# Sixteen constant matmuls, squares between key blocks, an earlier flag read and a re-cut last norm in an eight-core encoder step

**Profile.** The page is one execution under the profiler, slowest core; times in us unless marked ns, Lnnn a source line. Parts: engine busy times, 40 slices in busy tenths (PEclk is TensorE's granted clock), DMA queues, the critical chain, the costliest instruction groups (busy, mean ns, idle before and its releaser), DMA issues.

```text
span 418.1 us, 5705 instructions; the slowest of 8 cores (415.6 to 418.1 us)
## 1 busy us (share of the span) xinstructions
PE 402.5 (96%) x1981; PEld 318.6 (76%) x1981; DVE 304.4 (73%) x545; ACT 263.1 (63%) x415; POOL 13.1 (3%) x32
## 2 busy tenths in 40 slices
PE   5999999999999989999999999999999999999992
PEld 5776878888899767777777599788987777777761
DVE  5755648239675899999997457875759999899972
ACT  4865437263855877677776384875667777776652
POOL 3200020000000000000000200000000000000000
PEclk8799999999999999999999999999999999999998
DMA  7999738434738998999999999998799899999911
GB/s 203 321 324 287 239 107 246 143 100 150 253 90 267 297 339 250 333 340 335 343 324 319 345 298 329 337 315 292 238 280 317 293 288 348 332 340 321 269 54 56
DMA packets 32484, 111.48 MB, mean 267 GB/s; under 512 B 3864, under 2 KB 5160, under 8 KB 32448
## 3 DMA queue, kind: packets, MB, share of 16 engines
q1 hardware_dynamic: 30848, 106.25, 79.0%
q0 software_dynamic: 1600, 4.79, 3.7%
HBM read 109.14 MB, written 1.89 MB: 266 GB/s over the span
## 4 chain that ended last, share of the span: by engine, by line
PE 89%; DVE 4%; ACT 3%; DMA 1%; issue 1%; SPq 0%; ACTq 0%; DVEq 0%
PE banks L674 9%; PE banks L723 9%; PE banks L744 8%; PE banks L725 8%; PE banks L724 8%; PE banks L803 6%; PE banks L804 6%; PE banks L805 6%; PE banks L702 3%; PE banks L700 3%; PE banks L701 3%; PE banks L746 2%; PE banks L748 2%; PE banks L747 2%; PE banks L733 2%; ACT whi L1092 2%
## 5 line engine op out<-in xcount | busy, mean ns | idle before, releaser
L1392 DVE TENSOR_TENSOR wlo<-wraw,whi 128x1024 fp32r<-128x1024 f32 x149 | 178.3, 1221 | 40.5 <-ACT whi L1092 37.4
L1092 ACT ACTIVATE whi<-wraw 128x1024 fp32r<-128x1024 f32 x149 | 155.5, 1052 | 67.0 <-PE banks L725 38.3
L723 PE MATMUL banks<-whi,xf 128*128 128x512 f32 x176 | 77.1, 438 | 0.4 <-DVE wlo L1392 0.4
L725 PE MATMUL banks<-whi,xf 128*128 128x512 f32 x176 | 69.8, 396 | 0.0
L724 PE MATMUL banks<-wlo,xf 128*128 128x512 f32 x176 | 69.8, 396 | 0.0
L803 PE MATMUL banks<-whi,xhl 128*128 128x512 f32 x96 | 39.9, 415 | 3.1 <-DVE wlo L1404 3.1
L723 PEld LDWEIGHTS banks<-whi,xf 128*128 128x128 f32 x176 | 33.2, 188 | 11.9 <-issue 5.1
L744 PE MATMUL banks<-wraw,hid 128*128 128x512 f32 x88 | 41.9, 593 | 0.0
L724 PEld LDWEIGHTS banks<-wlo,xf 128*128 128x128 f32 x176 | 33.2, 189 | 10.7 <-issue 3.8
L725 PEld LDWEIGHTS banks<-whi,xf 128*128 128x128 f32 x176 | 33.1, 188 | 8.1
L804 PE MATMUL banks<-wlo,xhl 128*128 128x512 f32 x96 | 39.0, 406 | 0.0
(11 more groups left out here) (242 smaller groups left out, 582.8 us busy)
## 6 DMA issues: line engine op xcount, KB each, us to landing
wraw<-in_up SPq DMA_DIRECT2D x88, 512.0 KB, 8.0
wraw<-in_down SPq DMA_DIRECT2D x44, 512.0 KB, 9.8
wraw<-in_wv SPq DMA_DIRECT2D x8, 512.0 KB, 22.0
wraw<-in_wo SPq DMA_DIRECT2D x8, 512.0 KB, 8.0
wraw<-in_wout SPq DMA_DIRECT2D x8, 512.0 KB, 4.1
wraw<-in_wqb SPq DMA_DIRECT2D x8, 512.0 KB, 11.5
wraw<-in_wka SPq DMA_DIRECT2D x8, 512.0 KB, 12.8
wraw<-in_wva SPq DMA_DIRECT2D x8, 512.0 KB, 9.6
```

The source lines that it names most:

```text
L723: mm(out, xf[:, i, 0, :], hi, start=(i == 0), stop=False)
L725: ins = mm(out, xf[:, i, 1, :], hi, start=False, stop=(i == KT - 1))
L1092: a(whi[:, s % NSP, :], wraw[:, c % NRAW, :], ACT.Copy).then_inc(w_high, 1)
L1392: v.tensor_tensor(wlo[:, s % NSP, :], wraw[:, c % NRAW, :], fb(whi[:, s % NSP, :]), ALU.subtract).then_inc(w_split, 1)
```

**Starting point.**

| | us |
|---|---|
| runs | 418.88, 420.38, 420.41; median 420.38 |
| the profiled execution, its own time | 419.86 |
| its span on the slowest core (core 4) | 418.1 |
| spans of the eight cores | 415.6 to 418.1 |
| TensorE busy | 402.5 (96%) |
| VectorE busy | 304.4 (73%) |
| ScalarE busy | 263.1 (63%) |

**Reference program.**

```python
def trunk(x, ...):
    # layer 0
    x = x + mlstm_layer(x, ...)            # rmsnorm(x) @ w_in -> q, k, v, o, gates
    x = x + conv_ffn(x, ...)               # rmsnorm, up, causal conv of width 3, gelu, gate, down
    kv = rmsnorm(x, g_kv_norm) @ w_kv      # shared keys and values
    # layer 1
    x = x + stick_breaking_attention(rmsnorm(x, g) @ w_sb_q, k_all, v_all) @ w_sb_o
    x = x + conv_ffn(x, ...)
    y = rmsnorm(x, g_final)                # x * rsqrt(mean(x*x) + eps) * g_final
    return y, states, conv rows, k_new, v_new
```

**Modification.** It has six parts, in the order of the kernel.

- `WARM` goes from 12 to 16.
- The load of `gain` is issued by ScalarE as its first instruction instead of by SyncE as its first.
- ScalarE makes the first three squares of the first norm between the key blocks, behind the split of blocks 0, 1 and 2, and VectorE makes the first addition ahead of the fourth split.
- The last norm moves from `run_b` into a function `finish`. ScalarE and VectorE wait for the flag and load it ahead of `finish`, and the branch stays behind it.
- VectorE multiplies the second bank by `gfin` too, ahead of the root's last two steps; ScalarE scales both halves of y, one after the other, and `y_ready` becomes one semaphore.
- GpSimd issues the load of `gfin` once the second bank of queries is free, ahead of the store of v, and no more late in the last feed-forward.

```diff
-WARM = 12
+WARM = 16
...
+            if finish is not None:
+                finish(FAST_RUNS - 1)
             with eng.If(short == 1):
                 for r in range(FAST_RUNS, len(RUNS)):
                     run(r)
+                if finish is not None:
+                    finish(len(RUNS) - 1)
...
-                    if r == 0:
-                        dma.dma_start(gain[:, :], A["par"][:, C_MIXA:C_MIXA + KT]).then_inc(gain_loaded, 16)
...
             for c in range(2):
-                dma.wait_ge(y_ready[c], 1)
+                dma.wait_ge(y_ready, c + 1)
                 dma.dma_start(O["y"][:, c * 512:(c + 1) * 512], y2[:, c * 512:(c + 1) * 512]).then_inc(y_stored, 16)
...
+                def stream_square(m):
+                    if m >= NSQ0:
+                        act.wait_ge(sq0_used, (KT - 1) * n + max(m - NSQ0, 1))
+                    elif n and m == 0:
+                        act.wait_ge(sq0_used, (KT - 1) * n)
+                    a(sq0[:, m % NSQ0, :], xraw[:, m, :], ACT.Square).then_inc(sq0_ready, 1)
...
                     if m in SPLIT_AT:
                         split_until(s0 + SPLIT_AT.index(m) + 1)
+                        stream_square(SPLIT_AT.index(m))
                 split_until(s0 + 4)
-                for m in range(KT):
...
+                for m in range(NSQ0, KT):
+                    stream_square(m)
...
+                for c in range(2):
+                    copied(act, USE[r, "y", c])
                 act.wait_ge(y_root, n + 1)
-                a(y2[:, 0:512], xy[:, 0:512], ACT.Copy, scale=yst[:, 4:5]).then_inc(y_ready[0], 1)
+                for c in range(2):
+                    cols = slice(c * 512, (c + 1) * 512)
+                    a(y2[:, cols], xy[:, cols], ACT.Copy, scale=yst[:, 4:5]).then_inc(y_ready, 1)
...
+            act.dma_start(gain[:, :], A["par"][:, C_MIXA:C_MIXA + KT]).then_inc(gain_loaded, 16)
             act.wait_ge(warm_ready, 1)
...
+                    if m == KT - 1:
+                        add_squares(1)
                 split_until(s0 + 4)
-                for m in range(1, KT):
+                for m in range(2, KT):
                     add_squares(m)
...
+                freed(v.tensor_tensor(xy[:, 512:D], bank(second), gfin[:, 512:D], ALU.mult), second)
                 dve.wait_ge(y_raw, n + 1)
...
-                copied(dve, first)
-                dve.wait_ge(y_root, n + 1)
-                freed(v.scalar_tensor_tensor(out=y2[:, 512:D], in0=bank(second), scalar=yst[:, 4:5], in1=gfin[:, 512:D], op0=ALU.mult,
-                                             op1=ALU.mult), second)
-                copied(dve, second)
-                dve.sem_inc(y_ready[1], 1)
...
                 else:
+                    copied(pool, USE[r - 1, "qb", 1])
+                    last_gain()
                     for c in range(2):
                         copied(pool, USE[r, "va", c])
                     pool.dma_start(O["v"], vv[:, :]).then_inc(k_stored, 16)
-                copied(pool, USE[r, "ob", KT - 1])
-                pool.wait_ge(conv_ready, g_base(r) + LATE)
-                pool.dma_start(gfin[:, :], A["g_final"].broadcast_to([P, D])).then_inc(gfin_loaded, 16)
+                if general:
+                    copied(pool, USE[r, "ob", KT - 1])
+                    last_gain()
```

More of the change, by code:

```diff
@@ L476, in build @@
         flag_ready, y_stat, y_raw, y_root = sem("flag_ready"), sem("y_stat"), sem("y_raw"), sem("y_root")
-        y_ready = [sem(f"y_ready{c}") for c in range(2)]
+        y_ready = sem("y_ready")
         y_squared = sem("y_squared")
@@ L542, in build, with both_paths @@
         block = ctx.enter_context(nc.Block())
-        def both_paths(eng, run):
+        def both_paths(eng, run, finish=None):
             for r in range(FAST_RUNS):
@@ L572, in run @@
                     if r == FAST_RUNS:
-                        for c in range(2):
-                            dma.wait_ge(y_ready[c], 1)
+                        dma.wait_ge(y_ready, 2)
                         dma.wait_ge(k_stored, 2 * 16)
@@ L606, in run @@
                     if r >= FAST_RUNS:
-                        for c in range(2):
-                            dma.wait_ge(y_ready[c], B_NO[r] + 1)
+                        dma.wait_ge(y_ready, 2 * B_NO[r] + 2)
             both_paths(dma, run)
             for c in range(2):
-                dma.wait_ge(y_ready[c], 1)
+                dma.wait_ge(y_ready, c + 1)
                 dma.dma_start(O["y"][:, c * 512:(c + 1) * 512], y2[:, c * 512:(c + 1) * 512]).then_inc(y_stored, 16)
@@ L1353, in run_b, with finish @@
                 ffn(r, 1, s1, FIRST[r] + OFF_FFNB)
+            def finish(r):
+                n = B_NO[r]
                 act.preload_act_table_set(LN_EXP)
@@ L1373, in _ @@
             act.wait_ge(gain_loaded, 16)
-            both_paths(act, run)
+            both_paths(act, run, finish)
         @block.vector
@@ L1826, in _ @@
             dve.wait_ge(gain_loaded, 16)
-            both_paths(dve, run)
+            both_paths(dve, run, finish)
         @block.gpsimd
@@ L1882, in run_a, with last_gain @@
                     pool.dma_start(spill_v[w], vv[:, :]).then_inc(spilled, 16)
+            def last_gain():
+                pool.dma_start(gfin[:, :], A["g_final"].broadcast_to([P, D])).then_inc(gfin_loaded, 16)
             def run_b(r, general):
```

**Forecast.** TensorE, busy 96% of the span, was taken as the bound. With the clock kept, core 2 ends last: 416.7 - 0.35 - 0.3 = 416.05, plus 1.76 around the span is 417.8, plus 0.1 for luck 417.9 us; range 416.9 to 419.6.

**Effect.** Faster: a run takes 0.64% less time than it did.

| | before | after |
|---|---|---|
| median of the runs, us | 419.92 (6 runs, 418.88 to 420.41) | 417.12 (6 runs, 416.47 to 417.77) |
| the profiled execution, us | 419.86 | 417.77 |
| its span, slowest core | 418.1 (core 4) | 416.0 (core 2) |
| mean span of its eight cores | 416.76 | 414.86 |

The ratio is 0.9936, 95% interval 0.9921 to 0.995: faster by 0.64%. The forecast was 417.9 us in 416.9 to 419.6.

A forecast was written before the change was run, and what follows sets the result against it.

The forecast's parts named there:

- The likeliest case: Whole kernel: TensorE's clock stays up at the start and all gains sum; 417.0 to 418.7 us, chance 0.60.
- the allowance for luck: Whole kernel: 0.1 us added to the summed time for luck that remains between cores.
- two terms: Core 2: 0.35 us from loads issued earlier at the start, and 0.3 us from the end of the kernel.
- Part 1: Start: four more constant matmuls keep the clock up; core 4 gains 2.7 us, bounds nothing to 2.7.
- rival (b): Start: a late core still loses the clock, giving spans of 418.3 or 419.8 us; chance 0.25.
- Part 2: Start: gain moved to ScalarE's queue lets SyncE's first loads issue earlier; 0.35 us, bounds 0 and 0.44.
- Its side remark: Start: ScalarE's gain issue ends at 2.5 us, the first x lands at 4.2 or later, so nothing waits.
- Part 3: First norm: squares among key blocks end the additions 0.7 us earlier, removing waits of 0.3 to 0.5 on cores 3, 6, 7.
- about even: First norm, clock up: additions end at 25.4 us and TensorE comes for them at 25.5 or later.
- Part 4: Before the last norm: flag reads hide in waits, ScalarE's 0.46 us and VectorE's 0.54; VectorE branches right behind its last small operation.
- Part 5: Kernel end: ScalarE's two scalings delay SyncE's drain 0.66 us, SyncE becomes last; core 4 gains 0.85, core 1 0.2, core 2 0.3.
- Part 6: Last norm's weights leave GpSimd's queue at about 257 us instead of 388.2; price 0, without cover 1.6 us.

The follow-up runs named there:

- the seven with the changed start: Seven profiles: the changed kernel twice and five follow-up kernels that leave its start alone; the squares' sum starts at 26.66 us on average.
- the constants alone: The kernel before with sixteen constant matmuls instead of twelve, nothing else; ratio 0.999 to the kernel before.
- the last norm's weights late: The changed kernel with the last norm's weights loaded in the last feed-forward again; ratio 0.9945 to the kernel before.
- product behind root: The changed kernel with VectorE's product of y's second half placed behind its last small operation of the root; ratio 0.9941 to the kernel before.
- flag behind: The changed kernel with the flag waited for and read behind the last norm again; ratio 0.9949 to the kernel before.
- y split as before: The changed kernel with VectorE scaling and multiplying y's second half again, ScalarE scaling the first, flag still ahead; ratio 0.9934 to the kernel before.
- branch late: The changed kernel with VectorE's branch held until ScalarE has made the first half of y; ratio 0.9948 to the kernel before.

**Why the prediction was right, point by point.**

The likeliest case, clock kept and a supply-limited core last, is what happened. The profiled execution took 417.77 us against the sum's 417.8 before the allowance for luck, and core 2 was last with 416.0 against 416.05. That closeness is partly chance: on core 2 two terms were too small (the second block came 1.04 us earlier for 0.35, the tail fell by 0.69 for 0.3) and one wait was missing (0.85 for the sum), and they nearly cancel. The median of 417.12 is 0.8 below the forecast and at the lower end of the case's own range.

- **Part 1, the clock: right in mechanism, too simple in value.** With twelve constants 10 of 16 profiled core executions lost the clock near 9 us. With sixteen or more, in twelve profiles of eight cores, 2 of 96 did, and 3 more lost it later, at 14.7 to 17.2 us, each behind a wait of 1.9 to 2.1 us for the second block. The prediction took 2.7 us of core 4 as this part's. Alone the part gave 0.1%, as the squares' sum then held TensorE; in company it spares a core that would lose the clock 1.3 us beside a core that keeps it, and about 0.6 once the waits for weights have come in its place. On core 4 the start of the sum moved by 1.8 us with all parts together (28.60 to 26.78), not by 3.

  The Trainium skill, "TensorE: Matmul & The Clock Gate", Part 1, has 6, 11 or 14 cold matmuls in one kernel from run to run, and the prediction tied its rival (b), a late core that still loses the clock, to that. The traces agree that it is luck with twelve constants, where 10 of 16 lost the clock. With sixteen or more it was 5 of 96, so what ran ahead of the real work changed the odds by far more than luck left as it was.
- **Part 2, earlier loads: right in sign, not resolved in size.** 0.35 us predicted; the profile with gain back on SyncE is 0.26 us later than the average of the seven with the changed start, inside their spread, and its ratio says 0.3%. Its side remark was not right: x was said to land at 4.2 or later with nothing waiting, but on core 4 ScalarE waits for gain itself until 4.38. It costs nothing, since the first product is not on the path.
- **Part 3, the squares: the term was mis-sized.** The prediction took 0.3 to 0.5 us, on cores 3, 6 and 7 alone, and "about even" with the clock up. Undoing it costs 0.4 to 1.0 us of mean start, 0.7 against the average of the seven, and on eight cores rather than three. The reason is in the table: with the clock up TensorE would come for the sum 0.5 to 0.6 us too early on the average core, and up to 1.2. And "about even" missed where the fourth block's weights come late, as on core 2, where 0.85 us of wait remained.
- **Part 4, the flag: hidden as said**, ScalarE's idle time ahead of the first square 0.90 us. Its worth was put at VectorE's branch alone, and it is 0.5 us of tail.
- **Part 5, the tail: last engine right, size wrong.** SyncE's drain is last instead of VectorE's, the root is 0.45 late, the second store 0.67 later against the second square (3.73 for 3.06). But SyncE's drain should have come 0.66 later and came about 0.2 later (6.22 behind the second square on average, 6.03 before), as the stores landed in 2.1 to 2.5 us instead of 2.3 to 3.0. The tail fell by 0.7 to 1.2 us on the eight cores, by 0.7 on cores 1 and 2, for which 0.2 and 0.3 were predicted. The step that failed is the one that took a store's landing time as fixed: it hangs on when the branches are taken.
- **Part 6: right in its price of 0**, wrong in its place, since the second bank of queries is free only at 269.4 us, not at 257. ScalarE's 7.5 us of waits ahead of weight splits in 250 to 290 us are still all for TensorE.

So the mean went: 0.8 us by the tail, where the branches no longer meet the stores, and 0.8 to 1.1 us by the start. Of the start the squares are the part shown best. The earlier loads have a share whose size stays open, and the longer constants did not move the mean measurably; what they do is take most of the late cores away. The slowest core gained a little more than the mean in the two profiles (2.1 against 1.9), as a lost clock has become rare. It is not gone: one core at 418.4 with the constants alone and one at 417.6 with the last norm's weights late show it.

**What to carry to other kernels.**

Where two limits lie close to each other, taking one away shows nothing: test the pair, and read which wait grew when one part is made alone. Compare the mean of a stage over all cores with the slowest core: the first shows what a part is worth, the second which luck sets the time. At the end of a kernel, take far branches ahead of the last stores (0.7 us or more in the changed kernel), or what is gained by issuing the stores earlier is given back in their landing.

**What the runs showed of the hardware.**

**A far branch slows stores that are under way with it.** The same two 256 KB stores, by when VectorE and ScalarE branched (us behind the second square, medians of eight cores; landings are the least and the most of all cores). The last two columns are means: how long the stores' packets ran from first to last, and for how much of it a packet of instructions ran beside them.

| kernel | VectorE's branch | ScalarE's | stores issued | landing | tail | packets run | beside instructions |
|---|---|---|---|---|---|---|---|
| after | 2.11 | 2.41 | 3.11, 3.73 | 2.1 to 2.5 | 6.44 | 1.62 | 0.01 |
| product behind root | 1.74 | 2.52 | 2.66, 3.27 | 2.4 to 3.6 | 6.40 | 2.20 | 0.85 |
| flag behind | 2.68 | 2.91 | 3.11, 3.73 | 2.5 to 3.2 | 6.90 | 2.17 | 0.85 |
| y split as before | 2.88 | 1.92 | 2.66, 3.06 | 2.4 to 3.3 | 6.73 | 2.37 | 0.78 |
| branch late | 3.13 | 2.41 | 3.12, 3.73 | 2.5 to 3.4 | 7.37 | 2.56 | 1.07 |
| before | 3.47 | 2.41 | 2.66, 3.06 | 2.3 to 3.0 | 7.23 | 1.90 | 0.59 |

In all six the end lies 3.8 to 4.2 us behind the later of the two branches by these medians, although SyncE's drain is the last one in five of them. Only the branch of VectorE was moved by itself (branch late); in the other rows the stores or ScalarE's branch move too.

**The branch's own price is not fixed either.** From VectorE's branch to its drain it was 3.4 to 3.8 us before, and 2.8 to 3.1 in the changed kernel, where the branch comes ahead of the stores; in the kernel with the late branch it was 2.9 to 3.4.
